# Probabilities and values in two fp32r parts, three passes for their product, and the modulation's last sums taken before head 0

**Profile.** One profiled execution on the slowest core, in us unless ns is written; L12 is line 12 of the kernel. 1 busy time (PEld: TensorE's weight loads), 2 busy tenths in 40 slices (PEclk: granted clock), 3 DMA queues, 4 the chain that ended last, 5 costly groups with the idle time before them and its releaser, 6 DMA issues.

```text
span 1135.8 us, 15430 instructions
## 1 busy us (share of the span) xinstructions
PE 1037.4 (91%) x4558; PEld 712.5 (63%) x4559; DVE 738.4 (65%) x1001; ACT 434.8 (38%) x693; POOL 334.7 (29%) x305
## 2 busy tenths in 40 slices
PE   0999799999999999999899983799999999999976
PEld 0755576666666666665478872577777777777632
DVE  8279554555454555555478888777777777777636
ACT  0342434344333344433521102445555545555402
POOL 1000213242222323222324432233333333333226
PEclk9999899999999999999899995799999999999999
DMA  9977001111111211115222236589989785699565
GB/s 345 333 270 240 7 1 19 28 17 21 21 21 17 33 21 17 26 17 169 55 66 75 75 130 242 216 325 342 351 342 353 295 319 199 247 341 359 176 239 219
DMA packets 100453, 187.12 MB, mean 165 GB/s; under 512 B 70210, under 2 KB 70210, under 8 KB 85058
## 3 DMA queue, kind: packets, MB, share of 16 engines
q1 hardware_dynamic: 88724, 165.71, 42.3%
q0 software_dynamic: 10656, 16.80, 4.3%
q10 hardware_dynamic: 1040, 4.19, 1.1%
HBM read 181.21 MB, written 27.33 MB: 184 GB/s over the span
## 4 chain that ended last, share of the span: by engine, by line
PE 81%; DVE 9%; DMA 4%; issue 3%; ACT 2%; POOL 1%; SPq 0%; DVEq 0%; ACTq 0%; POOLq 0%
PE banks L610 75%; PE banks L921 3%; DVE kT_lo L1357 1%; DMA reg_work<-reg_work 1%; DVE reg_mod L1276 1%; PE banks L620 1%; DMA reg_up<-in_w_mod_dram 1%; PE banks L938 1%; DMA reg_x<-y_rows 1%; PE banks L868 1%; DMA reg_mod<-in_b_mod_dram 1%; DVE reg_h L1378 0%; PE banks L652 0%; DVE reg_up L1360 0%; DMA reg_work<-h_rows,idx_u 0%
## 5 line engine op out<-in xcount | busy, mean ns | idle before, releaser
L1664 DVE TENSOR_TENSOR wgu_lo<-gu_ring,wgu_hi 128x2048 fp32r<-128x2048 f32 x72 | 164.5, 2286 | 90.7 <-ACT wgu_hi L1217 89.4
L1217 ACT ACTIVATE wgu_hi<-gu_ring 128x2048 fp32r x70 | 134.0, 1915 | 131.7 <-PE banks L610 128.0
L1080 ACT ACTIVATE reg_work<-banks 128x512 f32<-128x512 f32 x192 | 93.4, 489 | 231.4 <-PE banks L610 231.0
L610 PE MATMUL banks<-reg_work 128*65 128x512 f32 (+3 forms) x384 | 155.8, 488 | 0.0
L1367 DVE TENSOR_REDUCE nm<-banks 128x1 fp32r<-128x128 f32 (+7 forms) x128 | 96.1, 756 | 80.8 <-PE banks L610 79.2
L610 PE MATMUL banks<-reg_x,reg_work 128*128 x288 | 129.6, 593 | 1.7 <-DVE reg_work L1675 1.7
L610 PE MATMUL banks<-qT_hi,kT_hi 97*128 97x512 f32 x192 | 121.4, 632 | 6.2 <-DMA qT_hi<-nm 4.7
L610 PE MATMUL banks<-wgu_hi,xgT_hi 128*128 128x512 f32 x288 | 116.9, 406 | 2.8 <-DVE xgT_lo L1654 2.8
L610 PE MATMUL banks<-wgu_hi,xgT_lo 128*128 128x512 f32 x288 | 113.7, 395 | 0.0
L610 PE MATMUL banks<-wgu_lo,xgT_hi 128*128 128x512 f32 x288 | 112.9, 392 | 0.0
L610 PEld LDWEIGHTS banks<-reg_x,reg_work 128*128 128x128 f32 x288 | 52.0, 190 | 53.6 <-issue 53.6
(11 more groups left out here) (303 smaller groups left out, 2053.7 us busy)
## 6 DMA issues: line engine op xcount, KB each, us to landing
gu_ring<-in_w_gate_dram SPq DMA_DIRECT2D x32, 1024.0 KB, 6.3
gu_ring<-in_w_up_dram SPq DMA_DIRECT2D x32, 1024.0 KB, 9.3
reg_x<-in_w_down_dram SPq DMA_DIRECT2D x32, 1024.0 KB, 8.0
reg_up<-in_w_mod_dram SPq DMA_DIRECT2D x16, 1024.0 KB, 6.6
reg_x<-in_x_dram SPq DMA_DIRECT2D x2, 2048.0 KB, 14.5
reg_klo<-in_w_mod_dram SPq DMA_DIRECT2D x4, 1024.0 KB, 5.9
reg_work<-in_w_mod_dram SPq DMA_DIRECT2D x4, 1024.0 KB, 5.3
reg_work<-inv_rows SPq DMA_DIRECT2D x32, 128.0 KB, 3.8
```

Source lines behind the costliest of these rows:

```text
L610: return nc.tensor.matmul(o, a, b, start=start, stop=stop, skip_group_check=True)
L1080: nc.scalar.activation(probs[c % 4][:, 0:w], PS[:, s_bank(c), 0:w], ACT.Exp).then_inc(exp_done, 1)
L1217: nc.scalar.activation(wgu_hi[half][:], raw[:, :, half * 4:half * 4 + 4, :], ACT.Copy).then_inc(gu_hi, 1)
L1664: dve_.tensor_tensor(wgu_lo[half][:], raw[:, :, half * 4:half * 4 + 4, :], wgu_hi[half][:].bitcast(F32), ALU.subtract).then_inc(gu_lo, 1)
```

**Timings so far.**

- time, median of three runs: 1136.7 us (1135.9 to 1138.12)
- profiled execution: 1137.55 us, span 1135.8 us, granted clock 0.971
- TensorE matmul (PE) busy: 1037.4 us, 91%
- VectorE (DVE) busy: 738.4 us, 65%
- ScalarE (ACT) busy: 434.8 us, 38%
- GpSimd (POOL) busy: 334.7 us, 29%
- exponentials of the blocks: 192, 93.4 us
- chain that ended last: PE 81%, DVE 9%, DMA 4%

**Reference program.**

```python
mod = (c_act @ w_mod[i] + b_mod[i])[:, None, :]
sh1, sc1, g1, sh2, sc2, g2 = jnp.split(mod, 6, axis=-1)
h = x * (1.0 + sc1) + sh1
...
def block(args):                       # 128 queries, all heads
    s = jnp.einsum('bqhd,bkhd->bhqk', qn, k_nope) + jnp.einsum('bqhr,bkr->bhqk', qr, k_rope)
    s = s.astype(jnp.float32) * scale
    s = jnp.where(key_pos[None, :] <= q_pos[:, None], s, -jnp.inf)
    p = jax.nn.softmax(s, axis=-1).astype(v.dtype)
    return jnp.einsum('bhqk,bkhd->bqhd', p, v)
...
x = _layer_norm(DN_ALPHA * x + (1.0 + g1) * y, ln_g[i, 0], ln_b[i, 0])
h = x * (1.0 + sc2) + sh2
y = _hier_moe(h, ...)
x = _layer_norm(DN_ALPHA * x + (1.0 + g2) * y, ln_g[i, 1], ln_b[i, 1])
```

**Patch.** Probabilities and values are each kept in two fp32r parts. ScalarE takes each block's exponential twice, once rounded to fp32r (`p_hi`) and once in fp32; VectorE subtracts them (`p_lo`). ScalarE's copy of a head's values is rounded (`v_hi`), and GpSimd subtracts (`v_lo`). The product is v_hi·p_hi + v_lo·p_hi + v_hi·p_lo. The partition sums of the modulation are made before head 0, as one row each, copied back into `acc` by ScalarE and stored to DRAM. In head 14 ScalarE's queue loads them, with ln_g and ln_b, as rows broadcast to all partitions, and w_o's load stands two blocks later; the modulation's fourth section comes in head 15. Several semaphores are merged.

```diff
@@ buffers
-        v_h = [reg_work[:, at0:at0 + T * (VH + 1)].rearrange("p (t d) -> p t d", t=T) for at0 in (6144, 10432)]
+        p_lo = [parts_at(f"p_lo{i}", "reg_work", 3 * S + i * 512, [P, 512]) for i in range(4)]
+        p_hi = [parts_at(f"p_hi{i}", "reg_mod", 2 * D + i * 512, [P, 512]) for i in range(4)]
+        v_hi = [parts_at(f"v_hi{i}", "reg_work", at0, [P, T, VH + 1]) for i, at0 in enumerate((6144, 10432))]
+        v_lo = [parts_at(f"v_lo{i}", "reg_mod", 4 * D + i * T * VH, [P, T, VH]) for i in range(2)]
@@ SyncE
+            sp.wait_ge(rows_taken, 8)
+            sp.dma_start(mod_rows, acc[0:1, 2 * D:]).then_inc(rows_stored, 16)
...
-            sp.wait_ge(qp_done, 2 * H)
-            sp.dma_start(Ga, ln_g[0, 0:1, :].broadcast_to([P, D])).then_inc(ld_ln, 16)
-            sp.dma_start(Ba, ln_b[0, 0:1, :].broadcast_to([P, D])).then_inc(ld_ln, 16)
@@ TensorE
             def values(h, hp, c):
...
-                pe.wait_ge(exp_done, h * CHUNKS + (c + 1))
+                pe.wait_ge(p_rest, h * CHUNKS + (c + 1))
                 if c == 0:
-                    pe.wait_ge(vh_out, h + 1)
+                    pe.wait_ge(v_rest, h + 1)
...
-                mm(PS[0:VH + 1, 6 + half, q0 - half * 512:q0 - half * 512 + w], v_h[hp][:, j, :], probs[c % 4][:, 0:w],
-                   j == 0, c in (3, CHUNKS - 1)).then_inc(pv_done, 1)
+                at = slice(q0 - half * 512, q0 - half * 512 + w)
+                mm(PS[0:VH + 1, 6 + half, at], v_hi[hp][:, j, :], p_hi[c % 4][:, 0:w], j == 0, False)
+                mm(PS[0:VH, 6 + half, at], v_lo[hp][:, j, :], p_hi[c % 4][:, 0:w], False, False)
+                mm(PS[0:VH + 1, 6 + half, at], v_hi[hp][:, j, :], p_lo[c % 4][:, 0:w], False,
+                   c in (3, CHUNKS - 1)).then_inc(pv_done, 1)
 
             def mod_row(m):
...
-                mm(PS[:, m % 2, :], ones[:], acc[:, sec * D + half * 512:sec * D + half * 512 + 512], True, True).then_inc(bc_done, 1)
+                mm(PS[0:1, m % 2, :], ones[:, 0:1], acc[:, 2 * D + m * 512:2 * D + m * 512 + 512], True, True).then_inc(rows_summed, 1)
@@ TensorE, head and what stands ahead of head 0
-                    if not nxt and 4 <= c < 8:
-                        mod_row(c - 4)
...
+            for m in range(4):
+                mod_row(m)
             zn_tile(T - 1)
+            for m in range(4, 8):
+                mod_row(m)
@@ TensorE, behind head 15
-            for m in range(4, 8):
-                mod_row(m)
@@ ScalarE
+            def row_taken(m):
+                act.wait_ge(rows_summed, m + 1)
+                nc.scalar.activation(acc[0:1, 2 * D + m * 512:2 * D + m * 512 + 512], PS[0:1, m % 2, :], ACT.Copy).then_inc(rows_taken, 1)
...
+                nc.scalar.activation(p_hi[c % 4][:, 0:w], PS[:, s_bank(c), 0:w], ACT.Exp)
                 nc.scalar.activation(probs[c % 4][:, 0:w], PS[:, s_bank(c), 0:w], ACT.Exp).then_inc(exp_done, 1)
...
-                        if c == 6 and isinstance(h, int) and h == H - 2:
-                            act.wait_ge(vh_out, H)
+                        if c == 3 and isinstance(h, int) and h == H - 2:
+                            act.wait_ge(qp_done, 2 * H)
+                            act.wait_ge(rows_stored, 16)
+                            for dst, src in ((Ga, ln_g[0, 0:1, :]), (Ba, ln_b[0, 0:1, :]), (A2, mod_rows[:, 2 * D:3 * D]),
+                                             (B2, mod_rows[:, D:2 * D]), (g1p, mod_rows[:, 0:D])):
+                                act.dma_start(dst, src.broadcast_to([P, D])).then_inc(ld_ln, 16)
+                        if c == 8 and isinstance(h, int) and h == H - 2:
+                            act.wait_ge(v_rest, H)
                             act.dma_start(wo_sb, w_o[0].rearrange("(k p) n -> p k n", p=P)).then_inc(ld_wo, 16)
...
+                        if c == 0:
+                            act.dma_start(g2p, mod_rows[:, 3 * D:4 * D].broadcast_to([P, D])).then_inc(rows_stored, 16)
@@ VectorE
-            def mod_row(m):
...
+            def modulation(c):
+
+                if c == 4:
+                    dve.wait_ge(ld_ln, 80)
+                    dve.wait_ge(pv_done, (H - 1) * CHUNKS)
+                    dve_.scalar_tensor_tensor(out=r_buf[0], in0=A2, scalar=1.0, in1=Ba, op0=ALU.add, op1=ALU.mult)
+                    then(dve_.scalar_tensor_tensor(out=A2, in0=A2, scalar=1.0, in1=Ga, op0=ALU.add, op1=ALU.mult))
...
+            def p_part(h, c):
+
+                w = chunk(c)[3]
+                dve.wait_ge(exp_done, h * CHUNKS + (c + 1))
+                dve_.tensor_tensor(p_lo[c % 4][:, 0:w], probs[c % 4][:, 0:w], p_hi[c % 4][:, 0:w].bitcast(F32),
+                                   ALU.subtract).then_inc(p_rest, 1)
+
             def head(h, hp, first, nxt, pair, pair_before):
                 n, np_ = h + 1, 1 - hp
                 for c in range(CHUNKS):
+                    if c < 5 or not nxt:
+                        p_part(h, c)
                     if nxt and c < 2:
                         rope(n, np_, c, c)
...
                     if nxt and c >= 6:
                         row_max(n, c - 4)
...
+                    if nxt and c >= 5:
+                        p_part(h, c)
+                    if not nxt:
+                        modulation(c)
@@ GpSimd
+            def v_parts(n, np_):
+                pool.wait_ge(vh_out, n + 1)
+                g_.tensor_tensor(v_lo[np_][:], V_all[:, :, bass.ds(n, 1), :].rearrange("p t o d -> p t (o d)"),
+                                 v_hi[np_][:, :, 0:VH].bitcast(F32), ALU.subtract).then_inc(v_rest, 1)
...
             with pool.Fori(0, 6) as hh:
                 q_parts(hh * 2 + 2, 0, wk_rest, hh + 2)
+                v_parts(hh * 2 + 2, 0)
                 wq_parts(hh * 2 + 3)
                 q_parts(hh * 2 + 3, 1, wq_rest, hh * 2 + 4)
+                v_parts(hh * 2 + 3, 1)
```

More of the change, by code:

```diff
@@ L63, in build_trunk @@
     y_rows = nc.dram_tensor("y_rows", [TOPK * S, D], F32, kind="Internal").ap()
+    mod_rows = nc.dram_tensor("mod_rows", [1, 4 * D], F32, kind="Internal").ap()
     inv_rows = nc.dram_tensor("inv_rows", [2, 512], F32, kind="Internal").ap()
@@ L296, in build_trunk @@
         c_ready = sem("c_ready")
-        ld_win = sem("ld_win")
+        ld_win_wv = sem("ld_win_wv")
         ld_wk = sem("ld_wk")
-        ld_wv = sem("ld_wv")
         ld_wo = sem("ld_wo")
@@ L314, in build_trunk @@
         krot_done = sem("krot_done")
-        krT_done = sem("krT_done")
+        turned_rope = sem("turned_rope")
         krT_out = sem("krT_out")
@@ L328, in build_trunk @@
         zlo_out = sem("zlo_out")
-        tab_turned = sem("tab_turned")
         tab_out = sem("tab_out")
@@ L345, in build_trunk @@
         exp_done = sem("exp_done")
+        p_rest = sem("p_rest")
+        v_rest = sem("v_rest")
         pv_done = sem("pv_done")
@@ L356, in build_trunk @@
         on_out = sem("on_out")
-        bc_done = sem("bc_done")
-        bc_out = sem("bc_out")
+        rows_summed = sem("rows_summed")
+        rows_taken = sem("rows_taken")
+        rows_stored = sem("rows_stored")
         ld_ln = sem("ld_ln")
-        ld_ln2 = sem("ld_ln2")
         ld_xs = [sem(f"ld_xs{i}") for i in range(2)]
@@ L450, in _ @@
                 sp.dma_start(pos_i[:], positions.rearrange("o (t p) -> p (o t)", p=P)).then_inc(ld_pos, 16)
-            sp.dma_start(win_sb, w_in[0].rearrange("(k p) n -> p k n", p=P)).then_inc(ld_win, 16)
+            sp.dma_start(win_sb, w_in[0].rearrange("(k p) n -> p k n", p=P)).then_inc(ld_win_wv, 16)
             sp.dma_start(x_tok[:, 4:8, :], x_t[:, 4:8, :]).then_inc(ld_x[1], 16)
@@ L481, in _ @@
             for k in range(2):
-                sp.dma_start(wv_raw[:, k, :].rearrange("p (h n) -> p h n", h=H), ukv[:, k, :, NOPE:]).then_inc(ld_wv, 16)
+                sp.dma_start(wv_raw[:, k, :].rearrange("p (h n) -> p h n", h=H), ukv[:, k, :, NOPE:]).then_inc(ld_win_wv, 16)
             load_wq(0)
@@ L588, in _ @@
                     load_down(E - 1)
-            sp.dma_start(lng2, ln_g[0, 1:2, :].broadcast_to([P, D])).then_inc(ld_ln2, 16)
-            sp.dma_start(lnb2, ln_b[0, 1:2, :].broadcast_to([P, D])).then_inc(ld_ln2, 16)
+            sp.dma_start(lng2, ln_g[0, 1:2, :].broadcast_to([P, D])).then_inc(ld_ln, 16)
+            sp.dma_start(lnb2, ln_b[0, 1:2, :].broadcast_to([P, D])).then_inc(ld_ln, 16)
             sp.wait_ge(y_all, 1)
@@ L629, in _ @@
                 xT_group(g)
-            pe.wait_ge(ld_win, 16)
+            pe.wait_ge(ld_win_wv, 16)
             pe.wait_ge(xT_out, KD)
@@ L754, in values @@
                 half, j, q0, w, diag = chunk(c)
-                pe.wait_ge(exp_done, h * CHUNKS + (c + 1))
+                pe.wait_ge(p_rest, h * CHUNKS + (c + 1))
                 if c == 0:
-                    pe.wait_ge(vh_out, h + 1)
+                    pe.wait_ge(v_rest, h + 1)
                 if c in (0, 4) and not (isinstance(h, int) and h == 0):
                     pe.wait_ge(un_out, h * 2 - (1 - half))
```

(69 more changed lines are left out.)

**After the run.** Change in run time: +4.8%.

The kernel after the change takes 1191.59 us (median of 4 runs, 1190.32 to 1192.66) against 1137.41 us before beside it: a ratio of 1.0477, 95% interval 1.0458 to 1.0495. It is slower by 54 us.

What follows compares the result with a forecast made beforehand. The prediction took TensorE to bound attention (busy 48.47 of 49.3 us in two heads). It summed 1136.7 + 17 + 3 + 4 - 3 - 4 to about 1153 us and forecast 1152 us, range 1122 to 1176.

Steps and rivals of the forecast that it cites:

- subtractions that take 1.7 us beside GpSimd: Early in each head, inside VectorE's part: three or four subtractions, such operations taking 1.7 us when beside GpSimd.
- the new wait: In each attention head: 2 to 3 us of added wait from the second exponential and VectorE's subtractions.
- 2 to 3 us of new wait in each head, against 1.3 saved: Net of added waits and TensorE's saving: +1.2 us a head, +17 us over the 14 steady heads.
- 6 us a head were put down for VectorE: VectorE's added subtraction in attention: about 0.6 us each, 6 us a head.
- the passes' saving of 1.3 us a head: TensorE's value product: fp32 pairs cost 7.9 us a head, three fp32r passes 6.6; about 1.3 saved, 20 over 16 heads.
- the rows ahead of head 0: Before head 0: eight modulation rows of 0.87 us each, half of them hidden, +3 us.
- the output weights' later load: At the ends: maxima no longer caught behind the output weights for 3.82 us, though more loads crowd there; -4 us.
- ScalarE's growth: In the last head: ScalarE's exponentials and wo_hi grow by 5.9 us, +4 us.
- the rows that leave the tail: At the kernel's end: the modulation rows no longer stand in the tail, -3 us.
- the way to the other side: Attention: VectorE and ScalarE absorb their work in existing waits; 20 us come through, 5 more at last head: 1113 us; faster 0.24.

**Why the prediction was right in direction and wrong in size.**

The forecast was 1152 us (1122 to 1176); the measured time was 1191.6 us. Slower was right.

**The main cause.** VectorE's new subtractions read both operands from SBUF, and each that starts while GpSimd is at an operation ends only a few tenths of a us behind it: 128 columns took 1.34 us beside GpSimd and 0.28 us alone. TensorE's value passes wait for them, and behind these waits its passes of 512 columns leave records of 0.63 us instead of 0.40, the clock of 1.2 instead of 2.4 GHz. Two runs show it from its two sides. With the second exponential left in its PSUM bank, so that the subtraction has one operand in SBUF, and no other change than that the bank's next scores wait for it, the first 14 heads fell from 383.1 to 343.8 us, and the kernel from 1191.6 to 1151.2 us. With GpSimd's subtractions cut to 4 columns and VectorE's left in SBUF the 14 heads fell to 344.8 us. So 39.3 us of the 52.6 us between the two spans are this one collision: 14.1 us of waits and 25.2 us of matmuls at the lower clock that they bring.

The Trainium skill has this as a rule: SBUF — State Buffer, section "Who interferes with whom", says that a VectorE instruction with two SBUF inputs contends with a GpSimd instruction that reads SBUF, that the ports they share are an exclusive lock and the order of issue decides which of the two blocks, and that a VectorE instruction with at most one SBUF input, outside the two-port modes, does not contend. By that rule the collision goes away with either operand moved or GpSimd's reading gone, and both runs agree: past head 0 the longest subtraction was 692 ns with an operand in PSUM, against 1665 ns, and with GpSimd's subtractions cut the long ones that are left, up to 1505 ns, stand beside its additions. The trace agrees on the order too: all 54 subtractions of the first 14 heads that started during an operation of GpSimd were long, and none where GpSimd's started second. That an instruction of GpSimd which only writes would not contend was not tried here.

**Right: the direction, and the size of the waits.** The forecast named subtractions that take 1.7 us beside GpSimd, in the stretch early in a head where VectorE's chain ends TensorE's work, and put the new wait at 2 to 3 us in each head. In the kernel after TensorE waits 0.82 and 1.56 us for the subtraction there, and its idle time over 14 heads is 34.9 us instead of 5.8, 2.1 us a head. It is in every second head only that TensorE waits for the subtraction, the one where VectorE makes the keys' second part (kT_lo) from two SBUF operands too; the forecast had it in each.

**Wrong, and the step that failed: TensorE's matmuls kept at their full-clock price.** "2 to 3 us of new wait in each head, against 1.3 saved" made +17 us over 14 heads; measured are +39.3. The sum had no term for the clock. The granted clock over these heads is 0.92, where it is 1.00 both with the PSUM operand and before. For the same matmuls TensorE is busy 348.25 us after the change and 323.07 with the PSUM operand: 25.2 us. In the forecast's own terms the 14 heads are 29.1 us of waits, less 15.0 saved on the matmuls at full clock (338.03 before, 323.07), plus 25.2 for the clock, which is 39.3. The missing term is nearly as large as all the new waits. That it comes from the collision is shown, since it is gone in both runs that take the collision away; what exactly in the waits lowers the clock stays open. The subtraction was mis-sized too: 6 us a head were put down for VectorE, it took 10.2, and 6.6 with the PSUM operand.

**Wrong: the passes' saving of 1.3 us a head.** With the three passes and GpSimd's part of the values alone, no subtraction and one exponential, the heads fell from 343.8 to 332.6 us, 0.8 us a head, and the whole kernel was level with before (1137.4 us, ratio 1.0008), since the rows and loads took back as much. The price of a pass was near: TensorE is busy 16.3 us less, 1.2 a head. But it is idle 5.0 us more, since a quicker product brings TensorE to the rough scores before VectorE has the row maxima (1.10 us on the chain in each head), a wait that the fp32 product had covered. Put together for the first 14 heads, from one run to the next (the terms are their differences, so the sum closes by itself): 343.8 less 11.2 for the passes, plus 3.9 for the second exponential, plus 7.3 for the subtraction with an operand in PSUM (343.8 less 336.5 without it), plus 39.3 for the collision, is 383.1 us. Taken out of the kernel after, the second exponential is worth 5.8 instead of 3.9.

**Wrong: the rows ahead of head 0, put at +3.** They cost nothing: head 0 starts at 170.0 us instead of 170.8. TensorE had stood still there for 3.17 and 3.00 us before the change, and its passes behind that ran at 0.63 us for 512 columns; with the rows in the gaps the same passes take 0.39. Before and after:

```profile
129.08 1.33 PE L652 MATMUL banks<-ident,reg_work 128*128 128x128 f32 x5 [3.17 <-DVE reg_work L1330]
133.41 0.76 PE L610 MATMUL banks<-qlat_hi,wq_hi 128*128 128x512 f32 x1 [3.00 <-DVE kvlat_lo L1309]
133.97 0.63 PE L610 MATMUL banks<-qlat_lo,wq_hi 128*128 128x512 f32 x1
...
134.74 0.39 PE L613 MATMUL banks<-qlat_lo,wq_hi 128*128 128x512 f32 x1
```

**Wrong: heads 14 and 15, put at -3 together (-4 for the output weights' later load, +4 for ScalarE's growth, -3 for the rows that leave the tail).** They cost 3.7 and 9.8 us, at a granted clock of 0.84 and 0.64 instead of 0.95 and 0.93. The maxima were to be caught no longer behind the output weights, a wait of 3.82 us; in the kernel after it is 5.07. With the product as before and only the rows and loads changed the kernel took 1148.6 us, and head 14 and what follows were 5.0 and 5.5 us longer. That kernel's trace has the reciprocals' transfer behind the loads (a wait of 6.86 us instead of 1.80), and one of the modulation's sums on VectorE beside GpSimd at 3.41 us instead of 1.21; that these are the reason is argued from the trace. The other 4.3 us of the last head come with the split product: without the subtraction the stretch takes 32.6 us, with its operand in PSUM 36.2, in the kernel after 36.7. So it is there the subtraction itself that costs, and the PSUM operand gives little back.

Two sums were a little off in themselves: the terms give 1153.7 us where 1152 was forecast, and the way to the other side 1111.7 where 1113 was written. Neither bears on the outcome.

**What to carry to other kernels.**

Before an operation with two SBUF operands goes to VectorE, look in the timeline at what GpSimd does at that moment, and price it with GpSimd's whole operation, not with its own columns; one operand left in PSUM took the collision away here with the same number and size of operations, and gave 40 us back (1191.6 to 1151.2); it did not make the change pay. When TensorE is bound and a change puts waits of about 1 us or more into it, look at the granted clock of that stretch too, and compare busy times for the same matmuls. A cheaper product on a bound engine is worth only what the next wait behind it lets through: 0.8 of 1.3 us a head here.

**What was not expected of the hardware.**

- The narrowest subtractions suffer most: 128 columns took 1.34 us beside GpSimd and 0.28 alone, 512 columns 1.65 and 0.69. The Trainium skill, VectorE: DVE Perf Modes, section "The TRN2 errata — SBUF-src ops pay a fixed extra latency per instruction", has 691 ns for an fp32 tensor_tensor add of 512 elements; the 0.69 us of the subtraction alone agree.
- ScalarE may write an exponential in place over the PSUM bank that it reads, and 512 columns take 0.60 us there as in SBUF; no wait of TensorE's matmuls of 0.1 us or more ended with the subtraction that then frees the bank.
- Waits of TensorE of 1.02 and 1.11 us for VectorE, one in each head, left the granted clock at 1.00 with the PSUM operand; 0.82 and then 1.56 us, in the kernel after, were followed by passes at 0.63 instead of 0.40 us.
- GpSimd is held up as well: before the change its subtraction of 96x512 took 1.67 us in the heads whose kT_lo VectorE makes from two SBUF operands, and 1.28 us in the others, where one operand of kT_lo is in PSUM. No run separates this from what else differs between the two heads.
